# Expert weights loaded as one 16 KB run per partition, with token columns and activations permuted to match

### Which function is being tuned?

```python
def expert(acc, e):
    w1, b1, w2, b2, ce = e
    gu = t @ w1 + b1
    gate = jnp.minimum(gu[:, :D_EXPERT], SWIGLU_LIMIT)
    up = jnp.clip(gu[:, D_EXPERT:], -SWIGLU_LIMIT, SWIGLU_LIMIT)
    act = (up + 1.0) * (gate * jax.nn.sigmoid(SWIGLU_ALPHA * gate))
    return acc + ce[:, None] * (act @ w2 + b2), None
```

### What was edited?

Each partition now receives four neighbouring rows of a 512-row part: row `p*4 + k` goes to partition `p`, block `k`. That is one run of 16 KB in DRAM, and the slot is written as one run too. The number of loads, their size, slots and waits are what they were. Since block `k` now holds rows `4p + k`, the other operands are permuted in the same way:

- `X2`: in each group of 512 features, column `j*128 + p` receives feature `4p + j`. ACT's four copies in a layer read PSUM with a step of four elements and write without gaps.
- `act_s`: column `j*128 + p` receives activation `4p + j`. DVE's multiplication reads both `up_s` and `sig_s` in SBUF with a step of four elements (16 bytes) and writes without gaps.

No instruction is added, taken out or moved on any engine; the line numbers shift by one or two.

```diff
                     def load_part(slot, src, dst=None, signal=None):
                         dst = ring[:, slot, :] if dst is None else dst
-                        sp_.dma_start(dst.rearrange("p (k n) -> p k n", n=D),
-                                      src.rearrange("o (k p) n -> p (o k) n", p=P)).then_inc(
-                                          arr[slot] if signal is None else signal, 16)
+                        sp_.dma_start(dst, src.rearrange("o (p k) n -> p (o k n)", p=P)).then_inc(
+                            arr[slot] if signal is None else signal, 16)
...
                     for n in range(4):
                         act.wait_ge(x2_mm, n + 1)
-                        A(X2[:, n // 2, (n % 2) * 512:(n % 2 + 1) * 512], ps[:, 2 + n, :],
-                          ACT.Copy).then_inc(x2_ev, 1)
+                        A(X2[:, n // 2, (n % 2) * 512:(n % 2 + 1) * 512].rearrange("t (j p) -> t j p", j=4),
+                          ps[:, 2 + n, :].rearrange("t (p j) -> t j p", j=4), ACT.Copy).then_inc(x2_ev, 1)
...
-                        V.tensor_tensor(act_s, up_s, sig_s, ALU.mult).then_inc(act_v, 1)
+                        V.tensor_tensor(act_s.rearrange("t (j p) -> t j p", j=4),
+                                        up_s.rearrange("t (p j) -> t j p", j=4),
+                                        sig_s.rearrange("t (p j) -> t j p", j=4), ALU.mult).then_inc(act_v, 1)
```

### Where does the old version spend its time?

The page is one execution under the profiler, slowest core; times in us unless marked ns, Lnnn a source line. Parts: engine busy times, 40 slices in busy tenths (PEclk is TensorE's granted clock), DMA queues, the critical chain, the costliest instruction groups (busy, mean ns, idle before and its releaser), DMA issues.

```text
span 1829.6 us, 22228 instructions
## 1 busy us (share of the span) xinstructions
PE 1758.5 (96%) x8560; PEld 1007.2 (55%) x8560; DVE 605.9 (33%) x1733; ACT 275.9 (15%) x611; POOL 3.8 (0%) x6
## 2 busy tenths in 40 slices
PE   3999999989999999999979999998999999999998
PEld 1756787744444445454438468877445454444444
DVE  2377245261212122121233863543522121212122
ACT  2033222120000000000030422212100000000001
POOL 0000000000000000000000000000000000000000
PEclk9999999999999999999989999999999999999999
DMA  9754634957699999999975445368667999999994
GB/s 333 270 179 144 236 139 160 345 214 276 250 403 403 407 404 406 403 407 402 401 264 199 161 171 189 141 238 317 255 250 273 401 408 402 406 405 405 407 401 183
DMA packets 176492, 551.52 MB, mean 301 GB/s; under 512 B 12720, under 2 KB 15536, under 8 KB 176304
## 3 DMA queue, kind: packets, MB, share of 16 engines
q1 hardware_dynamic: 167408, 546.20, 77.7%
q10 hardware_dynamic: 9024, 4.53, 1.1%
HBM read 548.31 MB, written 2.40 MB: 301 GB/s over the span
## 4 chain that ended last, share of the span: by engine, by line
PE 47%; DVE 2%; issue 1%; ACT 0%; DVEq 0%; ACTq 0%
PE ps L812 12%; PE ps L623 8%; PE ps L837 7%; PE ps L771 4%; PE ps L584 3%; PE ps L845 3%; PE ps L778 2%; PE ps L590 2%; PE ps L502 1%; PE ps L820 1%; PE ps L560 1%; PE ps L493 1%; PE ps L555 0%; PE ps L521 0%; PE ps L738 0%
## 5 line engine op out<-in xcount | busy, mean ns | idle before, releaser
L812 PE MATMUL ps<-ring,arena 128*64 128x512 f32 x2112 | 460.6, 594 | 0.0
L812 PEld LDWEIGHTS ps<-ring,arena 128*64 128x64 f32 x2112 | 148.7, 137 | 307.6 <-issue 307.6
L837 PE MATMUL ps<-ring,arena 128*64 128x512 f32 x1088 | 241.0, 595 | 0.0
L623 PE MATMUL ps<-hT,ring 128*128 128x256 f32 x768 | 171.4, 379 | 0.0
L1514 DVE TENSOR_SCALAR arena<-cst,arena 128x64 f32<-128x64 f32 x136 | 33.4, 310 | 398.6 <-PE ps L812 398.6
L623 PEld LDWEIGHTS ps<-hT,ring 128*128 128x128 f32 x768 | 144.1, 190 | 19.4 <-issue 1.0
L837 PEld LDWEIGHTS ps<-ring,arena 128*64 128x64 f32 x1088 | 75.1, 137 | 141.6 <-issue 141.6
L771 PEld LDWEIGHTS ps<-arena 128*128 128x128 f32 x1152 | 134.0, 192 | 34.5 <-issue 26.0
L771 PE MATMUL ps<-arena 128*128 128x128 f32 x1152 | 143.7, 278 | 6.6 <-DVE arena L1505 6.6
L623 PE MATMUL ps<-arena,ring 128*128 128x256 f32 x640 | 144.6, 380 | 2.9 <-ACT arena L1020 1.6
L1079 ACT ACTIVATE arena<-arena 128x512 f32<-128x512 f32 x34 | 21.4, 630 | 779.0 <-DVE arena L1592 779.0
(11 more groups left out here) (266 smaller groups left out, 1303.0 us busy)
## 6 DMA issues: line engine op xcount, KB each, us to landing
ring<-exp_w_dram SPq DMA_DIRECT2D x194, 2048.0 KB, 12.3
ring<-ada_w_dram SPq DMA_DIRECT2D x24, 2048.0 KB, 9.3
ring<-w_in_dram SPq DMA_DIRECT2D x12, 2048.0 KB, 11.0
ring<-w_merge_dram SPq DMA_DIRECT2D x12, 2048.0 KB, 9.0
ring<-w_out_dram SPq DMA_DIRECT2D x4, 2048.0 KB, 10.8
arena<-exp_w_dram SPq DMA_DIRECT2D x4, 2048.0 KB, 18.1
ring<-w_o_lru_dram SPq DMA_DIRECT2D x2, 2048.0 KB, 7.8
ring<-w_o_mla_dram SPq DMA_DIRECT2D x2, 2048.0 KB, 19.6
```

What stands on the lines that cost most here:

```text
L623: last = mm(out, slot[:, k, cols], src[:, k, :], start=k == 0, stop=k == nk - 1)
L812: last = mm(ps[c, h, :], xTg[:, 4 * part + k, c], w[i][:, k, h * 512:(h + 1) * 512], start=False, stop=True, skip_group_check=True)
L837: last = mm(ps[c, 2 + h, :], actT[:, f, c], w[i][:, f, h * 512:(h + 1) * 512], start=f == 0, stop=f == 3)
```

### How fast was the old version?

| what | value |
|---|---|
| median of 3 runs | 1831.88 us |
| span of the profiled execution, first to last instruction | 1829.6 us |
| PE busy | 1758.5 us, 96% of the span |
| DVE busy | 605.9 us, 33% |
| ACT busy | 275.9 us, 15% |
| moved by DMA | 551.52 MB, 301 GB/s over the span |
| mean granted TensorE clock | 0.989 |

### Faster or slower?

Run time went up by 0.72%.

The changed kernel takes 1844.53 us (median of 4 runs, 1843.65 to 1845.45) against 1831.99 us for the kernel before in the same comparison: 12.5 us slower, ratio 1.0072, 95% interval 1.0057 to 1.0086, that is 10.4 to 15.8 us. The profiled span went from 1829.6 to 1843.8 us. The predicted 1850.0 us was too high by 5.5 us; the sign and the place were as forecast.

A forecast was written before the change was run, and what follows sets the result against it. PE was taken as the bound, with an uncovered wait for the multiplication before the transposes. Loads and ACT's copies cost nothing; 34 pairs x 0.53 us = 18.1 us on 1831.9 gave 1850.0 us, range 1838 to 1866 us (0.80).

The forecast's parts named there:

- the sign and the place: Whole kernel: slower by more than 0.2%, chance 0.85, through PE's wait for the multiplication into `act_s` in 34 pairs.
- What bounds the kernel: PE sets the pair's 31.08 us; its 0.16 us wait for the multiplication before the transposes has no cover.
- The loads cost nothing and give nothing: Expert loads, hidden behind PE: six take 29.3 to 30.7 us a pair, costed at nothing for the kernel's time.
- The estimate of 429 GB/s: Expert loads at full load: rate for 16 KB runs, against 410 with 4 KB, if not cut into 4 KB again.
- long runs are slower: Rival on the expert loads: 16 KB runs slower, at 388 GB/s, loads become the bound, 1859 us; chance 0.04.
- give 0.1 us a pair: Rival on the expert loads: matmuls run quicker beside the changed DMA writes, 3.4 us gained, 1828.5 us; chance 0.02.
- ACT's copies: Four stepped copies into `X2` per layer: 1.7 us longer, no cost, since 2.58 us of cover precede the gather.
- The second tick for each column: ACT's stepped PSUM reads in the copies into `X2`: 0.84 ns more a column, 0.43 us a copy.
- two ticks, 1226 ns: DVE's stepped multiplication into `act_s`: 1226 ns in place of 692, 0.53 us more in each of 34 pairs.
- the step is not free: Denies the rival that the multiplication into `act_s` stays at 692 ns and the kernel at 1831.9 us; chance 0.13.
- both sources do not pay apart: Denies the rival of three ticks in the multiplication, 1759 ns, 36 us more, 1868 us; up to three ticks, chance 0.08.
- what is late next: After the longer multiplication nothing else becomes late; the longer period asks the DMA for 398 GB/s, less than before.

The follow-up runs named there:

- experiment 11: Kernel of 16 KB loads with the permutation in DVE's PSUM reads, multiplication into `act_s` cut into 384 and 128 columns, own signals: 1828.41 us, ratio 0.9972 against the kernel before.
- experiment 1: Changed kernel with only the `w1` loads and `X2` as changed, `w2` loads and the multiplication as before: 1833.12 us, ratio 0.9998 against the kernel before.
- experiment 2: Kernel before with only the multiplication into `act_s` reading with a step of four, all loads and `X2` as before: 1843.65 us, ratio 1.0070.
- experiment 4: Changed kernel with the step moved into DVE's gate and up reads of PSUM, multiplication as before: 1831.23 us, ratio 0.9994 against the kernel before.
- experiment 3: Changed kernel with ACT's sigmoid taking one step, so the multiplication has one stepped source, not two: 1843.22 us, ratio 1.0059 against the kernel before.
- experiment 12: Kernel before, 4 KB runs and no permutation, with the multiplication into `act_s` cut into 384 and 128 columns: 1826.70 us, ratio 0.9977.
- experiment 6: Changed kernel with one more gather chunk in front of the transposes, seven and one, not six and two: 1843.99 us, ratio 1.0062 against the kernel before.
- experiment 7: Kernel before with one more gather chunk in front of the transposes, seven and one, not six and two: 1839.26 us, ratio 1.0039.
- experiment 9: Changed kernel without half of its products with `w1`, all weights still loaded: 1752.14 us, ratio 0.9557 against the kernel before, period 29.38 us where loads bind.
- experiment 10: Changed kernel with the multiplication reading without gaps and writing `act_s` with a step of 128 elements: 1842.79 us, ratio 1.0054 against the kernel before.
- experiment 5: Changed kernel with the multiplication unstepped and PE's transposes reading `act_s` with a step of four: 1834.43 us, ratio 1.0007 against the kernel before.
- experiment 8: Kernel before without half of its products with `w1`, all weights still loaded: 1786.46 us, ratio 0.9748, period 30.72 us where loads bind.

### Why was the prediction right?

**What bounds the kernel.** Right. The 0.16 us in front of the transposes was a wait with no cover: 0.40 us more on the multiplication became 0.40 us more on the period (31.08 to 31.48), and of the 0.16 us themselves experiment 11 got 0.13 back.

**The loads cost nothing and give nothing.** Right. The estimate of 429 GB/s, worked out from the runs of 2 and 4 KB, met the 428 to 429 that were measured where loads are the bound, and the packets show that a run of 16 KB is not cut into 4 KB. In the kernel itself experiments 1, 2 and 4 leave no part of the time to them that can be told from nothing. The rivals in which long runs are slower, or give 0.1 us a pair, fall with the same rows.

**ACT's copies.** The forecast of no cost came true, but not through the cover: 598 ns before and after. The second tick for each column, which was taken as the bound, was not seen in these reads of PSUM. The gather behind the copies was longer in this trace, 3.84 us before and now

```profile
377.13 5.25 PE L770 MATMUL ps<-arena 128*128 128x128 f32 x32 [1.78 <-DVE arena L1504]
```

with a granted clock of 0.50 from 378 to 380 us, the lower of its two levels (1.2 GHz), against 1.00 in the same two microseconds before. PE had stood still for 1.78 us ahead of it, as it had in the kernel before. The copies are not the cause: with the same copies it took 3.84 us in experiment 3, and without them 5.29 in experiment 12.

**The multiplication.** The mechanism, a stepped multiplication on the path with nothing to cover it, was right and the size too high: the mis-sized term is "two ticks, 1226 ns", 0.53 us added, where 1095 ns were measured, 0.40 us added; PE's wait for it became 18.5 us in all where some 23 were forecast. From 512 columns that is 1.04 + 403/512 = 1.83 ns a column, some 1.76 ticks and not two. 34 x 0.403 = 13.7 us lie near the 14.2 us of the span, and within the 10.4 to 15.8 us of the runs. The two rivals on the term fall: the step is not free in SBUF, and both sources do not pay apart (1086 ns with one, 1095 with two). That two ticks came so near is in part luck. They were taken from scans, for which the prediction itself names another reason, and from the thought that each element needs a fetch of its own; the runs do not show that, since 1.76 is not a whole number, one stepped source costs what two cost, and the same step in PSUM costs nothing. What in the engine takes the time stays open.

The Trainium skill, "Vector Engine (DVE) Microarchitecture Reference", section "Measured stream behaviour on trn2", gives 1.75 ns a column for two sources that step 72 or 152 words at every element and 1.71 for a destination that hops 4 KiB; with 1.83 for a step of 4 words and, from 1056 ns, 1.75 for the write, this case's traces agree to some per cent. Its 2.50 for a step of 24 words did not occur here. What "VectorE: DVE Perf Modes" of the Trainium skill says in "Mode 1× (REGULAR) — the baseline", a result in each cycle and no assumptions on strides, read as the prediction read it, does not hold for the reads of SBUF in these traces; it holds for those of PSUM in experiment 4.

**The forecast of what is late next** was that nothing follows. True of the change: the loads, which were to be asked for 398 GB/s, moved 399 in a pair. But experiments 6 and 7 show how near the next wait was. The copy behind the transposes had some 0.07 us to spare, and moving 0.44 us of matmuls out of its cover cost more than the wait was worth in the kernel before.

### What carries over to other kernels?

A resource that looks full is not the bound until something waits for it: look for its name in the waits of the engine that sets the time, before paying anything to make it faster. When a layout for the DMA forces a permutation on the compute side, put it where the read is free (here the copies and clamps out of PSUM), and keep it off the instruction that the critical engine waits for. Cover is shared: what is moved in front of one wait is taken from the next.

### What did the runs show of the hardware?

- On DVE a float32 operand in SBUF that is read with a step of 16 bytes makes a 128x512 multiplication 1086 to 1098 ns long in place of 692 (changed kernel and experiments 2, 3, 6 and 9), with one such source or with two; a write in steps of 512 bytes makes it 1056 ns (experiment 10).
- ACT's sigmoid from SBUF with a step of 16 bytes took 1155 ns in place of 630 (experiment 3): 525/512 = 1.03 ns more for each column, against 0.84 ns that a column takes without a step in ACT's copies.
- Reads of PSUM with the same step cost nothing: 690 and 680 ns on DVE (experiment 4), 598 ns on ACT (changed kernel).
- PE's weight loads from SBUF with that step took 210 ns in place of 140 (experiment 5).
- The expert loads moved 410 GB/s in runs of 4 KB and 428 to 429 in runs of 16 KB at full load (experiments 8 and 9).
- Products of PE that waited for a copy of DVE started 0.25 us after the copy's end (experiments 6 and 7).
